# The output projection of an mLSTM stage: sixteen block products per two tiles, or seven larger ones

## The edit

Two prompt tiles, 2p and 2p+1, are projected together as a 2 x 2 block product in Winograd's form, seven block products (P1 to P7) in place of eight. Each is four matmuls, a 128 x 512 operand from the two tiles with a 512 x 512 block of `w_out` or a sum of blocks. Step 2p+2 does P6, P1, P7 and P2, step 2p+3 does P5, P4 and P3. VectorE makes the sums T1 and T2 of the transposed mixes at the start of the even step, GpSimd T3 and T2's partner (into `low[1]`). ScalarE copies three partial results out of PSUM (U2, V1, s5), GpSimd adds two (U2, s5), and VectorE puts the four blocks together in its residuals. GpSimd makes the four sums of weights (each 128 x 2048) in steps 0 and 1. Projection begins at step 2 instead of step 1 and ends with one more half step after the loop; the sample tile is projected as before. Banks: `mixT0` goes from bank 1 to bank 5 and `y1` from 5 to 1, beside `num1`. The rows x are loaded into two buffers, when the older of them has been stored.

```diff
-        mixT = sb("mixT", [P, KD, P])
+        low, high = ([sb(f"{n}{v}", [P, 4, P]) for v in range(2)] for n in ("low", "high"))
+        T1, T2 = (sb(f"T{j}", [P, 4, P]) for j in (1, 2))
+        at = 2 * SLOT
+        S = [K["big"][:, at + j * 2048:at + (j + 1) * 2048].rearrange("p (k n) -> p k n", n=512)
+             for j in range(3)] + [sb("S4", [P, 4, 512])]
+        U2, U3, T3 = (K["big"][:, at + 6144 + j * 512:at + 6656 + j * 512] for j in range(3))
+        T3 = T3.rearrange("p (k n) -> p k n", n=P)
+        V1, s5 = K["cs"][:, :, :].rearrange("p t c -> p (t c)")[:, 0:512], K["g_mout"]
+        W11, W12, W21, W22 = (w_out[:, 4 * i:4 * i + 4, 512 * j:512 * j + 512] for j in range(2) for i in range(2))
         bank = [ctx.enter_context(nc.psum_tensor(f"m_bank{i}", [P, 512], F32)) for i in range(8)]
         filled = [sem(f"filled{b}") for b in range(8)]
...
+        BANK = {"num0": 0, "qwT": 0, "num1": 1, "y1": 1, "C": 2, "qk1": 3, "y0": 4, "turn": 5, "mixT0": 5, "D": 6, "mixT1": 6,
                 "qk0": 7}
+        LAST = TILES + 1
         order = [(n, 0) for n in ("turn", "qk0", "qk1", "D")] + [("turn", 1), ("qwT", 0)]
...
             order += [(n, t + 1) for n in ("qk0", "qk1") if ahead]
             order += [("C", t)] if now else []
+            order += [("y0", t), ("y1", t)] if behind else []
             order += [(n, t) for n in ("mixT0", "mixT1") if now]
+        order += [("y0", LAST), ("y1", LAST)]
         count, fills = {}, [0] * 8
         for name, t in order:
...
-                    if t - 1 + RING < TILES:
-                        load_rest(t - 1 + RING)
+                if t >= 1 and t - 1 + RING < TILES:
+                    used(sp, "mixT1", t - 1)
+                    load_rest(t - 1 + RING)
+                if t >= 3 and t % 2:
+                    store(t - 3)
+                    store(t - 2)
                 if t == TS:
                     store_state(PROMPT)
             store_state(SAMPLE)
+            store(TS - 2)
+            store(TS - 1)
...
         @block.gpsimd
         def _(pool):
+            def corner(p):
+                used(pool, "y0", 2 * p + 2)
+                pool.wait_ge(s5_out, p + 1)
+                nc.gpsimd.tensor_tensor(s5, U3, s5, ALU.add).then_inc(c22_out, 1)
+
             for t in range(TILES):
                 n = rows(t)
+                if t >= 2 and t % 2 == 0:
+                    p = t // 2 - 1
+                    used(pool, "mixT1", 2 * p + 1)
+                    nc.gpsimd.tensor_tensor(T3, high[1][:, :, :], low[1][:, :, :], ALU.subtract).then_inc(t_pool, 1)
+                    pool.wait_ge(t_dve, 2 * p + 2)
+                    pool.wait_ge(t_pool, 2 * p + 1)
+                    nc.gpsimd.tensor_tensor(low[1][:, :, :], high[0][:, :, :], T2[:, :, :], ALU.subtract).then_inc(t_pool, 1)
                 pool.wait_ge(h_mean, t + 1)
                 nc.gpsimd.tensor_tensor(ms[:n, 8:12], ms[:n, 4:8], K["expo"][:n, 0:MH], ALU.pow).then_inc(h_rstd, 1)
+                if t >= 2 and t % 2 == 0:
+                    pool.wait_ge(v1_out, t // 2)
+                    pool.wait_ge(p6_out, t // 2)
+                    nc.gpsimd.tensor_tensor(U2, V1, U2, ALU.add).then_inc(u2_out, 1)
+                elif t >= 3:
+                    corner(t // 2 - 1)
+                if t == 0:
+                    pool.wait_ge(w_in, 48)
+                    nc.gpsimd.tensor_tensor(S[0], W21, W22, ALU.add).then_inc(w_summed, 1)
+                    pool.wait_ge(w_summed, 1)
+                    nc.gpsimd.tensor_tensor(S[1], S[0], W11, ALU.subtract).then_inc(w_summed, 1)
+                elif t == 1:
+                    nc.gpsimd.tensor_tensor(S[2], W11, W21, ALU.subtract).then_inc(w_summed, 1)
+                    pool.wait_ge(w_summed, 2)
+                    nc.gpsimd.tensor_tensor(S[3][:, :, :], W12, S[1], ALU.subtract).then_inc(w_summed, 1)
                 if t == 8:
                     pool.wait_ge(next_w_in, 32)
                     for s in range(2):
                         weight_sums(nc.gpsimd, pool, *pair_slot(K, s), P, next_w_summed, 4 * s)
+            corner(NT // 2 - 1)
             pool.wait_ge(next_w_summed, 8)
...
-            def project(t, half):
-                n = rows(t)
-                o, fill = claim(pe, f"y{half}", t)
-                for part in range(2):
-                    used(pe, f"mixT{part}", t)
-                for k in range(KD):
-                    mm = nc.tensor.matmul(o[:n, :], mixT[:, k, :n], w_out[:, k, half * 512:(half + 1) * 512],
-                                          start=(k == 0), stop=(k == KD - 1))
-                mm.then_inc(fill, 1)
+            def product(o, weights, operand, begin):
+                for k in range(4):
+                    mm = nc.tensor.matmul(o[:, :], operand[:, k, :], weights[:, k, :], start=begin and k == 0, stop=(k == 3),
+                                          skip_group_check=not begin)
+                return mm
+
+            def project_first(t):
+
+                p = t // 2 - 1
+                Y, y_filled = claim(pe, "y0", t)
+                if p == 0:
+                    pe.wait_ge(w_summed, 2)
+                pe.wait_ge(t_dve, 2 * p + 2)
+                product(Y, S[1], T2, True).then_inc(p6_done, 1)
+                X, x_filled = claim(pe, "y1", t)
+                used(pe, "mixT0", 2 * p)
+                product(X, W11, low[0], True).then_inc(p1_done, 1)
+                if p == 0:
+                    pe.wait_ge(w_summed, 3)
+                pe.wait_ge(t_pool, 2 * p + 1)
+                pe.wait_ge(p6_out, p + 1)
+                product(Y, S[2], T3, False).then_inc(y_filled, 1)
+                used(pe, "mixT1", 2 * p)
+                pe.wait_ge(v1_out, p + 1)
+                product(X, W12, high[0], False).then_inc(x_filled, 1)
+
+            def project_second(t):
+                p = t // 2 - 1
+                Y, y_filled = claim(pe, "y0", t)
+                product(Y, S[0], T1, True).then_inc(p5_done, 1)
+                X, x_filled = claim(pe, "y1", t)
+                pe.wait_ge(t_pool, 2 * p + 2)
+                product(X, W22, low[1], True).then_inc(x_filled, 1)
+                if p == 0:
+                    pe.wait_ge(w_summed, 4)
+                used(pe, "mixT1", 2 * p + 1)
+                pe.wait_ge(s5_out, p + 1)
+                product(Y, S[3], high[1], False).then_inc(y_filled, 1)
...
             def turned_mix(t):
                 n = rows(t)
-                if t >= 1:
-                    done(act, "y1", t - 1)
-                for half in range(2):
+                if t >= 2:
+                    done(act, "y1", t)
+                    if t % 2:
+                        done(act, "y0", t)
+                    else:
+                        act.wait_ge(t_pool, t)
+                for half, dst in enumerate((low, high)):
                     o, free = take(act, f"mixT{half}", t)
-                    nc.scalar.activation(mixT[:, 4 * half:4 * half + 4, :n], by_head(o[:, :], n), ACT.Copy).then_inc(free, 1)
+                    nc.scalar.activation(dst[t % 2][:, :, :n], by_head(o[:, :], n), ACT.Copy).then_inc(free, 1)
+
+            def partial(t):
+
+                p = t // 2 - 1
+                X, Y = bank[BANK["y1"]], bank[BANK["y0"]]
+                if t % 2 == 0:
+                    act.wait_ge(p6_done, p + 1)
+                    if p >= 1:
+                        used(act, "y0", t - 1)
+                        act.wait_ge(u2_out, p)
+                    nc.scalar.activation(U2, Y[:, :], ACT.Copy).then_inc(p6_out, 1)
+                    act.wait_ge(p1_done, p + 1)
+                    if p >= 1:
+                        used(act, "y0", t - 2)
+                    nc.scalar.activation(V1, X[:, :], ACT.Copy).then_inc(v1_out, 1)
+                else:
+                    act.wait_ge(p5_done, p + 1)
+                    if p >= 1:
+                        act.wait_ge(x1_ready, 2 * p)
+                    nc.scalar.activation(s5, Y[:, :], ACT.Copy).then_inc(s5_out, 1)
...
-            def residual(t, half):
-                n, u, s, v = rows(t), t % RING, which(t), t % 2
+            def operands(p):
+                used(dve, "mixT0", 2 * p + 1)
+                nc.vector.tensor_tensor(T1[:, :, :], low[1][:, :, :], low[0][:, :, :], ALU.subtract).then_inc(t_dve, 1)
+                dve.wait_ge(t_dve, 2 * p + 1)
+                used(dve, "mixT1", 2 * p + 1)
+                nc.vector.tensor_tensor(T2[:, :, :], high[1][:, :, :], T1[:, :, :], ALU.subtract).then_inc(t_dve, 1)
...
+            C0, C1 = slice(0, 512), slice(512, 1024)
+
+            def gate_and_add(v, c):
+
+                ch.link(nc.vector.tensor_tensor(xo[v][:, c], xo[v][:, c], gate[:, PROMPT, c], ALU.mult))
+                return nc.vector.tensor_tensor(xo[v][:, c], xo[v][:, c], x[v][:, c], ALU.add)
+
+            def residual_first(t):
+                p = t // 2 - 1
+                o, free = take(dve, "y0", t)
+                dve.wait_ge(v1_out, p + 1)
```

(106 more changed lines are left out.)

## The program it belongs to

```python
hm = rmsnorm(hm, g_out).reshape(bsz, t, M_HEADS * M_DV) * jax.nn.sigmoid(mo)
mixed = jnp.concatenate([o_mla, hm], axis=-1) * jax.nn.silu(z)
y = mixed @ w_out            # 1024 x 1024
x = x + gate * y
```

## The kernel as it stood

| what | value |
|---|---|
| time, median of 3 runs (lowest to highest) | 3564.16 us (3561.65 to 3564.26) |
| the profiled execution: its own time, its span | 3558.83 us, 3557.2 us |
| busy share of the span | PE 94%, DVE 48%, ACT 29%, POOL 15% |
| 1780 to 1820 us, inside the stage: PE busy, DVE, ACT, POOL | 39.20, 21.96, 6.34, 2.45 of 40.00 us |
| granted TensorE clock there, and from 1590 to 1620 us | 1.00 and 0.62 of full speed |
| DVE add of 128x512 in the stage (L1733), mean | 703 ns |
| ACT evacuation of 128x512 (L1676), mean | 595 ns |
| DVE idle before the first copy of `heads` (L1744), until PE's numerators end | 1.00 us |
| POOL sums of 128x512 in step 8 (L375 to L380), each | 1.26 to 1.71 us |

### One profiled run, no edit

The page is one execution under the profiler, slowest core; times in us unless marked ns, Lnnn a source line. Parts: engine busy times, 40 slices in busy tenths (PEclk is TensorE's granted clock), DMA queues, the critical chain, the costliest instruction groups (busy, mean ns, idle before and its releaser), DMA issues. The chain is left out here.

```text
span 3557.2 us, 47071 instructions
## 1 busy us (share of the span) xinstructions
PE 3354.7 (94%) x17889; PEld 2201.7 (62%) x17889; DVE 1696.4 (48%) x2790; ACT 1042.7 (29%) x2719; POOL 539.2 (15%) x543
## 2 busy tenths in 40 slices
PE   6999999999989999989997889999999987899998
PEld 3555555555546777765553656666678887666665
DVE  3122222222235555545553556566552256678774
ACT  1121211212125555431110621343221165232232
POOL 0000000000020000000100322222220011444341
PEclk9999999999979999999999899999999988899999
DMA  8521212212164100005332322332112189565652
GB/s 282 189 73 56 80 58 77 76 56 78 46 167 107 50 22 22 18 22 186 105 106 60 96 63 77 95 112 85 52 49 70 43 232 263 172 180 144 171 165 71
DMA packets 361634, 362.33 MB, mean 102 GB/s; under 512 B 129651, under 2 KB 296350, under 8 KB 359262
## 3 DMA queue, kind: packets, MB, share of 16 engines
q1 hardware_dynamic: 316150, 323.66, 30.6%
q10 hardware_dynamic: 40376, 19.62, 2.3%
q0 software_dynamic: 4912, 16.39, 1.6%
HBM read 231.45 MB, written 128.15 MB: 101 GB/s over the span
## 5 line engine op out<-in xcount | busy, mean ns | idle before, releaser
L2246 PE MATMUL d_bank<-d_H,k_big 128*128 128x384 f32 (+1 forms) x1728 | 526.9, 460 | 0.0
L596 PE MATMUL a_bank<-k_big,a_hT 128*128 128x512 f32 x1024 | 444.9, 592 | 0.0
L2246 PEld LDWEIGHTS d_bank<-d_H,k_big 128*128 128x128 f32 x1728 | 325.5, 191 | 173.1 <-issue 0.8
L596 PEld LDWEIGHTS a_bank<-k_big,a_hT 128*128 128x128 f32 x1024 | 192.1, 190 | 229.7 <-issue 229.6
L1120 PE MATMUL c_ps<-k_big,c_q 96*128 96x512 f32 (+3 forms) x576 | 235.9, 540 | 0.0
L3189 PE MATMUL r_bank<-k_w_next,r_mixT 128*128 128x512 f32 x512 | 234.7, 607 | 0.0
L1577 PE MATMUL m_bank<-m_w_out,m_mixT 128*128 128x512 f32 x512 | 222.6, 593 | 0.0
L2426 DVE SCALAR_TENSOR_TENSOR k_big<-d_xb,k_wconv,k_big 128x768 f32<-128x768 f32 (+1 forms) x216 | 191.1, 954 | 0.0
L1247 ACT ACTIVATE c_prob<-c_ps,c_negmax 128x1024 f32<-128x1024 f32 (+7 forms) x200 | 170.3, 856 | 50.7 <-DVE c_negmax L1326 32.5
L1329 DVE TENSOR_REDUCE c_part<-c_ps 128x1 f32<-128x1024 f32 (+8 forms) x136 | 129.1, 972 | 102.1 <-PE c_ps L1120 83.3
L1577 PEld LDWEIGHTS m_bank<-m_w_out,m_mixT 128*128 128x128 f32 x512 | 96.0, 190 | 115.0 <-issue 115.0
(11 more groups left out here) (424 smaller groups left out, 5131.5 us busy)
## 6 DMA issues: line engine op xcount, KB each, us to landing
k_n_kv<-scratch_qkv SPq DMA_DIRECT2D x17, 1024.0 KB, 5.2
a_w_ada<-in_c_w_ada SPq DMA_DIRECT2D x16, 768.0 KB
k_big<-in_c_w_in SPq DMA_DIRECT2D x12, 1024.0 KB, 6.7
scratch_qkv<-k_big SPq DMA_DIRECT2D x64, 192.0 KB, 2.1
l_kT<-scratch_g_kT SPq DMA_DIRECT2D x17, 512.0 KB, 5.3
l_qT<-scratch_g_qT SPq DMA_DIRECT2D x17, 512.0 KB, 6.0
k_n_kT<-scratch_g_kT SPq DMA_DIRECT2D x17, 512.0 KB, 6.0
r_qT<-scratch_g_qT SPq DMA_DIRECT2D x17, 512.0 KB, 7.8
```

Of the source, the lines that this page charges most:

```text
L596: mm = nc.tensor.matmul(o[:n, 0:w], hT[u][:, k, :n], weights[:, k, at:at + w], start=(k == 0), stop=(k == KD - 1))
L2246: mm = nc.tensor.matmul(o[:, 0:u.n], w[:, k, :], h[:, k, offs[u.r]:offs[u.r] + u.n], start=begin, stop=end, skip_group_check=adds)
```

## Measured

About level: a run takes 0.49% more time than it did.

| kernel | time, median (lowest to highest) | ratio to before, 95% interval |
|---|---|---|
| before | 3564.16 us (3561.34 to 3565.09, 5 runs) | |
| after | 3579.25 us (3578.26 to 3583.55, 5 runs) | 1.0049 [1.0038, 1.0060] |

The change makes the kernel slower by 15.1 us, 1.3 us above the top of the range. In it the stage, from TensorE's first instruction to VectorE's last, takes 369.5 us (1595.17 to 1964.63) where it took 344.5 (1594.53 to 1939.00), so the whole difference is in the stage.

The account below looks back on a forecast made before the run. The prediction took TensorE to bound the stage. Its terms, -28 -3 +20 +6 +3, summed to -2 us, within error nothing; with a start possibly at a lowered clock it said 3565 us, range 3553 to 3578.

Parts of the forecast that it names:

- the start: Start of the stage: step 2 about 8 us earlier than before, 13.9 us of projection moved behind it, a loss of 6.
- the wait: Even steps, before the transposes of qw: TensorE waits 2.4 to 3.3 us more in each of seven, about 20 us.
- the bank move: Moving mixT0 to another bank ends the 0.40 us wait before the numerators, worth about 3 us in odd steps.
- smaller terms: The half step at the end, and GpSimd's sums in step 8 against a fuller VectorE, cost about 3 us.
- what the change saves: Odd steps: seven products for eight save 3.48 us each, 27.8 us over eight pairs; the ended bank wait about 3.
- GpSimd's part: Even steps: T3 beside VectorE stretches an operation, 1.64 instead of 0.69 us, so the bank's release goes from 7.6 to 8.6.
- VectorE's own list: Even steps: five more operations at about 0.73 us put the numerators' bank release at 7.6 us, before 4.97.
- a lowered clock only for the start: The start of the stage may also run at a lowered clock; no separate size was given.
- The rival: Even steps: GpSimd stretches three or four VectorE operations, the wait becomes 5 us, the time 3578 us; chance of slower 0.31.

## Afterwards

### Why the prediction was wrong

The forecast was 3565 us in a range of 3553 to 3578; the time is 3579.25, against 3564.16 before.

**The main cause of the slower time is the order of VectorE's work in every second step.** TensorE has to wait there until VectorE frees the bank of the numerators, behind five residual operations and two sums of operands, and it pays twice: 3.9 us of idle time in each of six steps, and then a first product that takes 4.7 to 6.1 us in place of 3.60. With only the last four of the residual operations moved to where VectorE is idle, all work kept, the kernel took 3549.26 us: 30.0 us less, and 14.9 less than before the change. So the saving in products was real and was lost here.

**The steps that failed.** The forecast's terms added up to -2 us and the measured ones to +25.1, in the profiled executions. Of the 27.1 us between them, the slow products after the waits, for which there was no term, are 14.2; the start is 9.1; the wait, with the bank move, is 4.9; smaller terms give back 1.

**Right: what the change saves.** Odd steps fell from 19.57 to 15.57 us, 3.88 of it by the quarter of the projection (3.48 us) and the 0.40 us wait on the moved bank. The instructions of the products fell from 512 to 448.

**Right in mechanism, too small in size: the wait.** The prediction named the wait, its place and its cause, and gave 2.4 to 3.3 us more than before in seven steps, about 20 us. Counted from the numerators, it measured 4.1 us more in six steps, and 3.0 in the last, where the product waits for T2 itself: 27.5 us. But 0.5 of each 4.1 is that the numerators start sooner, mostly by the bank move. From the odd step's last product to the transposes, as the forecast counted, 5.24 us became 8.83, which is 3.6 more. The term that was mis-sized is GpSimd's part. The forecast let it stretch one VectorE operation, by a microsecond; it stretched two, a 128x512 product from 0.69 to 1.64 us and a 128x4 operation from 0.16 to 1.06. With both GpSimd operations made later, the wait was 2.0 us instead of 3.9; with one of them made later, 3.0. VectorE's own list was priced a little too high, which hid part of this: 7.6 us from product to release, where 7.0 were measured with both GpSimd operations out of the way. The forecast had taken the bank to come free when both halves of the releasing operation had ended; the first half frees it.

**Missing: the clock in the even steps.** The prediction spoke of a lowered clock only for the start (up to step 2 it was granted 0.61, and 0.79 before). It had no term for what happens after each of the waits it forecast, 14.2 us in the profiled execution; the granted clock was 0.61 over the transposes and the slow product, and 0.87 over a whole even step. That this is a second charge and not part of the wait was shown by filling the idle time with a product that nobody reads: the transposes waited as long as before, the first product came back to 3.60 us, and the kernel was 9.4 us faster (3569.87) with more work in it.

**Wrong: the start.** "I estimate step 2 about 8 us earlier than before" failed: it came 1.2 us later. The step that failed is that GpSimd's first two sums cost their time by delaying GpSimd's power for tile 1. They did not delay it: GpSimd had been idle for 3.80 us when the input of the power came. They held VectorE instead: operations of 0.4 to 0.7 us took 3.8 to 5.0, each until the 4.5 to 4.9 us GpSimd instruction beside it was over, and all four sums did so. The Trainium skill states this on the page "SBUF — State Buffer", section "Who interferes with whom": a VectorE instruction with two SBUF inputs contends with a GpSimd instruction that reads SBUF, the contention is an exclusive lock, and the order of issue decides who blocks. The trace agrees, with a 4.73 us operation that started 0.13 us after a 4.58 us one and ended 0.28 after it; and with the sums cut in quarters, two operations that read one input from PSUM kept their 0.88 us together beside GpSimd, while the next one, with its inputs in SBUF, took 1.75 in place of 0.69. The forecast had the row for it (1.64 us beside a GpSimd operation) and applied it to the steps but not to the start, where GpSimd's instructions are four times as long. With the sums left out, on the kernel with the residuals moved, step 2 began 13.4 us sooner and the time fell by 13.9 us, to 3535.35. Cutting each sum into four shorter instructions did not help (3582.11 us): the same total then reached into step 2.

**The rival.** The prediction's way to 3578 us was that GpSimd stretches three or four operations in each even step. The time came out there, but not by that way: GpSimd stretched two, and the slow products and the start made up the rest.

One thing stays open. The profiled pair is 24.5 us apart and the medians 15.1; the terms named here add up to the former, and which of them is smaller in the other runs has not been seen. Part of the gap may lie in the kernel before: its mean granted clock was 0.966 in the profiled execution and 0.961 to 0.964 in the 21 runs that were timed beside the experiments, while the kernel after had 0.958 in all five of its runs.

### What to carry to other kernels

When a change frees the bounding engine, follow the engine that now has more to do through its list, up to the operation that hands a buffer back: work that is not needed at once belongs behind that operation, and here moving four operations was worth 30 us. Price an idle stretch of TensorE with the slower products after it as well (2.1 us on 3.9 here). A GpSimd operation can hold up a VectorE operation that reads both inputs from SBUF by up to its own length, so count it in VectorE's list and ask how long each instruction is.

### What the runs showed of the hardware

TensorE's clock fell after waits much shorter than a step. Of all waits before the transposes or the first product of a step in the seven traces after the change, counted by whether that product took 4.7 us or longer (3.6 to 3.7 otherwise):

| TensorE idle just before | followed by a slow product |
|---|---|
| 0.7 to 1.2 us | 1 of 14 |
| 1.3 to 1.6 us | 2 of 7 |
| 2.0 to 2.5 us | 6 of 9 |
| 3.0 us and longer | 21 of 21 |

So one and the same wait is followed by either, and a wait of 3 us by slow products each time. The granted clock has two levels, 2.4 and 1.2 GHz. At the lower one (granted clock 0.50 at the start of the stage) eight matmuls of the numerators took 2.06 us that take 1.06 to 1.13 later. So, as an estimate from these rows, a product of 3.60 us would take about twice that there, and the 4.7 to 6.8 us are products that ran partly or nearly wholly at the lower level. Where the wait was filled with a product without use, the next product took 3.60 us in all six steps. The Trainium skill's page "TensorE: Matmul & The Clock Gate", section "What's actually happening", says that the throttled state is the default and activity releases it; the trace agrees, in that the second product of each such step takes 3.60 us again.
